# First loads of a stage issued in the stage in front, x and y kept on chip around the attention, store waits of two stages moved into their successors

**Trace summary.** How to read it: one execution, slowest core, us unless ns; L and a number is a source line. 1 busy time by engine, 2 the same in 40 slices (tenths; PEclk the granted TensorE clock), 3 DMA queues, 4 the chain that set the end, 5 groups by cost and what they waited for, 6 DMA issues and landing times. The chain is left out here.

```text
span 1762.8 us, 39069 instructions; the slowest of 8 cores (1745.5 to 1762.8 us)
## 1 busy us (share of the span) xinstructions
PE 1462.9 (83%) x16314; PEld 1060.1 (60%) x16416; DVE 1084.8 (62%) x1967; ACT 767.5 (44%) x1365; POOL 421.6 (24%) x320
## 2 busy tenths in 40 slices
PE   3898988999948679999999899987775799589678
PEld 2665666655525357777777777777664455266444
DVE  4887777877657266666666666666646442245442
ACT  4555665544444234454444544444332323344331
POOL 0212212210026243333333333322311122100011
PEclk8999999999979869999999999998987799689789
DMA  6263444465664333222222222223452810450350
GB/s 177 99 185 127 144 136 136 137 190 189 221 223 147 122 86 87 74 74 74 74 81 79 79 81 80 80 73 98 128 146 86 258 68 20 131 184 13 114 179 26
DMA packets 137895, 207.40 MB, mean 118 GB/s; under 512 B 59228, under 2 KB 63404, under 8 KB 137720
## 3 DMA queue, kind: packets, MB, share of 16 engines
q1 hardware_dynamic: 137720, 204.90, 37.9%
HBM read 145.96 MB, written 58.90 MB: 116 GB/s over the span
## 5 line engine op out<-in xcount | busy, mean ns | idle before, releaser
L1806 ACT CAST a_tu<-a_pm 128x512 f16<-128x512 f32 x192 | 113.2, 590 | 230.9 <-PE a_pu L1492 230.4
L607 POOL TENSOR_TENSOR a_rn<-a_ss,a_minus_half 128x8 f32<-128x8 f32 x34 | 82.8, 2436 | 400.7 <-DVE a_ss L681 400.7
L777 PE MATMUL a_pk<-a_wk,a_mix_high 128*128 128x512 f32 x272 | 150.3, 553 | 21.9 <-DVE a_wk_low L817 18.5
L2012 DVE TENSOR_TENSOR a_sc<-a_psc,masks 128x512 f32<-128x512 f32 x128 | 82.4, 685 | 113.5 <-PE a_psc L1450 95.0
L1936 POOL TENSOR_TENSOR a_sc<-a_sc,masks 128x512 f32<-128x512 f32 x64 | 93.4, 1460 | 234.8 <-DVE a_sc L2012 234.8
L1490 PE MATMUL a_pm<-a_tu,a_mp 128*128 128x64 f16 x1536 | 120.3, 196 | 29.6 <-DVE a_mp L2052 29.6
L2052 DVE TENSOR_TENSOR a_mp<-a_pm,masks 128x512 f16<-128x512 f32 x192 | 124.4, 680 | 25.1 <-PE a_pm L1480 24.9
L1490 PEld LDWEIGHTS a_pm<-a_tu,a_mp 128*128 128x128 f16 x1536 | 101.3, 99 | 58.3 <-DVE a_mp L2052 41.9
L1492 PE MATMUL a_pu<-a_mp,a_tu 128*128 128x64 f16 x1536 | 119.2, 195 | 0.0
L1806 ACT CAST a_tu<-a_pu 128x512 f16<-128x512 f32 x192 | 114.9, 599 | 0.0
L778 PE MATMUL a_pk<-a_wk,a_mix_low 128*128 128x512 f32 x272 | 108.5, 399 | 0.0
(11 more groups left out here) (524 smaller groups left out, 4060.8 us busy)
## 6 DMA issues: line engine op xcount, KB each, us to landing
factors<-a_stage SPq DMA_DIRECT2D x110, 256.0 KB, 3.0
a_wr<-in_a_w_in SPq DMA_DIRECT2D x8, 2048.0 KB, 10.8
a_xs<-in_x_tiles SPq DMA_DIRECT2D x20, 516.0 KB, 5.5
tok_b<-a_bh SPq DMA_DIRECT2D x34, 256.0 KB, 3.5
tok_k<-a_kh SPq DMA_DIRECT2D x34, 256.0 KB, 4.1
a_fac_a<-factors SPq DMA_DIRECT2D x16, 512.0 KB, 4.0
a_fac_t<-factors SPq DMA_DIRECT2D x16, 512.0 KB, 4.4
a_fac_k<-factors SPq DMA_DIRECT2D x16, 512.0 KB, 5.3
```

Source lines behind the costliest of these rows:

```text
L607: nc.gpsimd.tensor_tensor(rn[:, :], ss[:, :], minus_half[:, :].to_broadcast([P, HH]), ALU.pow).then_inc(rn_ready, 1)
L777: nc.tensor.matmul(out, high[:, j, :], w_high[:, j, cols], start=(j == 0), stop=False)
L1806: last = nc.scalar.copy(half_cols(tu[t % 2][:, group[g], i, :], b, i), src)
L2012: nc.vector.tensor_tensor(sc[:, 0:2 + t % 2:1 + t % 2, 4 * q + e:4 * q + 4:2, :], psc[e][:, :].rearrange("p (i n c) -> p n i c", i=2, n=2) ...
```

**Old kernel.**

- median of 3 runs: 1767.64 us (1764.16 to 1810.84)
- the profiled execution's own time: 1764.51 us
- its span on the slowest core (core 2): 1762.8 us
- spans of the 8 cores: 1745.5 to 1762.8 us
- PE, PEld, DVE, ACT, POOL busy: 83%, 60%, 62%, 44%, 24% of the span
- mean granted TensorE clock: 0.929
- data moved: 207.4 MB, mean 118 GB/s

**Task.**

```python
# layer 0 (16 heads of 64)
xr, xw, xk, xv, xa, xg = (x + (xprev - x) * mu[j] for j in range(6))
r, k, v, gate = xr @ w_in[0], xk @ w_in[1], xv @ w_in[2], silu(xg @ w_in[3])
...                                            # decay w_t, iclr a_t, kk_t from low-rank products
def step(S, inp):                              # one token
    sa = einsum('bhvk,bhk->bhv', S, -kk_t)
    S = S * w_t + sa (x) (kk_t * a_t) + v_t (x) k_t
    return S, einsum('bhvk,bhk->bhv', S, r_t)
out = ((groupnorm(o) * gn_g + gn_b + bonus) * gate) @ w_out
# layer 1
k, v = layer_norm(x, kv_ln_g, kv_ln_b) @ w_kv
q, gate = x @ w_in[:, :1024], silu(x @ w_in[:, 1024:])
out = (sink_softmax_attention(q, k, v) * gate) @ w_out
# tail of both layers
x = layer_norm(ALPHA * x + out, ln_g[i], ln_b[i])
x = x + sigmoid(x @ ple_w_gate[i]) * (p[i] @ ple_w_proj[i])
```

**Patch.** Five hand-overs between stages are changed.

- **1 to 2.** SP issues, ahead of the stores of stage 1's last half (`store_unit(T, 1)`), the first x tile of stage 2 (516 KB) and its first four pieces (512 KB each). The store waits leave the end of stage 1; in stage 2 each of SP, ACT, POOL and DVE has them in its own queue. The mixing constants `mu` stay on chip from stage 1 on.
- **2 to 3.** In its third tile stage 2 issues the three factor tiles of stage 3's tile 0, once the buffers they share are free. Stage 2's store waits move into stage 3, on four engines.
- **3 to 4.** Stage 3 issues y of tiles 0 and 1, three pieces, x and p of tile 0, behind waits for the cut of `w_out`, and ahead of its last store of `mixed`. In stage 4 the turn of the packed sample rows (`s_turn(1)`) goes behind the first product, and ACT cuts the three pieces ahead of `s_take(1)`.
- **4 to 5.** Stage 4 issues the first four pieces of stage 5. The rows of x stay in the buffers `z1`, `z0`; stage 5 no longer loads them, nor the sample's.
- **5 to 6.** Stage 5 issues the first three pieces of stage 6. Its result y stays in its buffers: neither stored to `gated` nor waited for nor loaded. x of stage 6 is still loaded.

```diff
@@ phase_a1, SP
+            sp.wait_ge(low_filled, TILES)
+            sp.wait_ge(k_filled, UNITS)
+            sp.dma_start(fed.x[:, :, :], io["x_tiles"][PRE]).then_inc(fed.x_loaded, 16)
+            for k in range(HB):
+                load_ahead(sp, fed.rooms[k], blocks(io["a_w_in"][0, 2]), k, halves[0], fed.pieces[k])
             store_unit(T, 1)
             sp.wait_ge(out_sems["shift"], 32)
-            for h in range(2):
-                sp.wait_ge(bk_stored[h], 32 * TILES)
...
-            for g in range(4):
-                sp.wait_ge(stage_stored[g], 32 * stores_of(g, TILES))
@@ WeightCuts.load
+            if n < self.ahead:
+                continue
@@ phase_a2: SP, ACT, POOL, DVE
-            sp.dma_start(mu[:, :, :], io["mu_cols"]).then_inc(mu_loaded, 16)
+            early.wait_for_stores(sp)
-            load_x(0)
...
             cuts.take_high(act, 0, range(3))
+            early.wait_for_stores(act)
             high_and_rough(0, (V,))
...
+            early.wait_for_stores(pool)
...
             mix(0, (V,))
+            early.wait_for_stores(dve)
             cuts.take_low(dve, 0)
...
+                if t == TILES - 1:
+                    for k in (V, G):
+                        sp.wait_ge(mix_ready[k], TILES)
+                    sp.wait_ge(v_stored[1], 16)
+                    for dst, kind, loaded in ((scored.a, A_, scored.a_loaded), (scored.t, B_, scored.bk_loaded), (scored.k, K_, scored.bk_loaded)):
+                        sp.dma_start(dst[:, :, :], io["factors"][rows(0), kind, :, :]).then_inc(loaded, 16)
@@ phase_a3: SP, DVE (ACT and POOL wait in the same way)
-            load_a(0)
-            load_scored(0)
+            gates_out.wait_for_stores(sp)
             load_x(0)
...
                 if c == T - 1:
+                    sp.wait_ge(y_stored, 32)
+                    sp.wait_ge(x_filled, T)
+                    sp.wait_ge(cuts.low_ready, NB)
+                    sp.dma_start(ahead.of["y0"][:, :], io["mixed"][rows(0), :]).then_inc(ahead.y_loaded[0], 16)
+                    for k in range(3):
+                        load_ahead(sp, ahead.rooms[k], io["ple_w_gate"][0].rearrange("(j p) n -> p j n", p=P), k, slice(0, HALF), ahead.pieces[k])
...
-            nc.vector.memset(st[:, :, :], 0.0).then_inc(zeroed, 1)
             for i in range(3):
                 nc.vector.tensor_copy(mp[i][:, :, :], ...).then_inc(mp_set, 1)
+            gates_out.wait_for_stores(dve)
+            nc.vector.memset(st[:, :, :], 0.0).then_inc(zeroed, 1)
@@ phase_out
-            load_y(0, 0)
-            s_load_y()
-            cuts.load(sp, 0, range(2))
-            load_xp(0, 0)
+            sp.wait_ge(s_zeroed, 2 if shared else 1)
+            if shared:
+                s_load_y()
+            else:
+                load_xp(0, 0)
             s_load_xp()
-            cuts.load(sp, 0, range(2, 4))
-            load_y(1, 1)
+            cuts.load(sp, 0, range(3, 4))
...
+                if t == n_tiles and fed:
+                    sp.wait_ge(z_ready, 2 * n_tiles)
+                    sp.wait_ge(turn_filled, turned(n_tiles - 2, "y1"))
+                    for k in range(HB):
+                        load_ahead(sp, fed.rooms[k], blocks(io["b_w_in"][0]), k, halves[0], fed.pieces[k])
@@ phase_b, SP
-            for t in range(N):
-                sp.dma_start(x[t], io["x1"][rows(t + HALO), :]).then_inc(x_loaded[t], 16)
...
-                sp.dma_start(io["gated"][rows(t + HALO), :], y[t % 2][:, :]).then_inc(y_stored[t % 2], 16)
...
+            sp.wait_ge(y_ready, 2)
+            sp.wait_ge(gate_filled, 2 * N)
+            for k in range(3):
+                load_ahead(sp, ahead.rooms[k], io["ple_w_gate"][1].rearrange("(j p) n -> p j n", p=P), k, halves[0], ahead.pieces[k])
```

More of the change, by code:

```diff
@@ L237, in phase_a1 @@
             parts.append((high, low, rough))
+        dT = [sb(f"dT{i}", [P, NB, P]) for i in range(2)]
+        xs = [sb("xs0", [P, NB, P + 1]), later_x]
+        mix_r = sb("mix_r", [P, NB, P])
+        par = sb("par", [P, 3, D])
         hidden = sb("hidden", [RANK, 2, P])
@@ L255, in phase_a1 @@
         ss, rn = sb("ss", [P, HH]), sb("rn", [P, HH])
-        stage = [sb(f"stage{i}", [P, HB, P]) for i in range(4)]
         bank = lambda name: ctx.enter_context(nc.psum_tensor("a1_" + name, [P, 512], F32))
@@ L789, with __init__ @@
     PIECES = HB
-    def __init__(self, nc, sem, parts, room):
+    def __init__(self, nc, sem, parts, room, loaded=None):
         self.nc, self.parts, self.room = nc, parts, room
-        self.loaded = [sem(f"piece_loaded{i}") for i in range(len(room))]
+        self.ahead = len(room) if loaded else 0
+        self.loaded = loaded or [sem(f"piece_loaded{i}") for i in range(len(room))]
         self.high_ready, self.low_ready = sem("cut_high"), sem("cut_low")
@@ new lines, with __init__, wait_for_stores @@
+class GateStores:
+    def __init__(self, held):
+        self.v, (self.gmul, self.gadd, self.sample) = [held.sem(f"v_stored{i}") for i in range(2)], (held.sem(n + "_stored") for n in ("gmul", "gadd", "sample"))
+    def wait_for_stores(self, eng):
+        eng.wait_ge(self.v[0], 32)
+        eng.wait_ge(self.v[1], 16)
+        eng.wait_ge(self.gmul, 16 * (T - PRE))
+        eng.wait_ge(self.gadd, 16 * (T - PRE))
+        eng.wait_ge(self.sample, 16 * 3 * GROUPS)
+class ScoredAhead:
+    def __init__(self, held):
+        self.k, self.t, self.a = (held.view(f"fac_{n}", 4 * D * i, [P, NB, P]) for i, n in enumerate("kta"))
+        self.a_loaded, self.bk_loaded = held.sem("fac_a_loaded"), held.sem("bk_loaded")
@@ new lines, with __init__ @@
+OUT_ORDER = [("y0", "y1", "x1", "x0", "z1", "z0", "pT0", "sig", "c"),
+             ("y0", "y1", "sig", "x1", "x0", "z0", "pT0", "c", "z1")]
+class OutAhead:
+    def __init__(self, held, name, order, extra=None):
+        self.of, at = dict(extra or {}), 0
+        for n in order:
+            shape = [P, PLE // P, P] if n == "pT0" else [P, D]
+            if n not in self.of:
+                self.of[n] = held.view(f"{name}_{n}", at, shape)
+            at += 4 * int(np.prod(shape[1:]))
+        self.rooms = [self.of[n] for n in ("sig", "c", "z1")]
+        self.pieces = [held.sem(f"{name}_piece{i}") for i in range(3)]
+        self.y_loaded, self.xp_loaded = None, None
+        if extra is None:
+            self.y_loaded, self.xp_loaded = [held.sem(f"{name}_y_loaded{i}") for i in range(2)], held.sem(name + "_xp_loaded")
@@ L842, in phase_a2 @@
         wg, wg_low = weight_parts(nc, "a2_wg", arena)
-        par = sb("par", [P, 2, D])
-        mu = sb("mu", [P, 6, NB])
-        xs = [sb(f"xs{i}", [P, NB, P + 1]) for i in range(2)]
+        sb("from_a1", [P, X_BYTES // 4 + HB * D])
+        piece, second_v, gmul, gadd = fed.rooms
         dT = sb("dT", [P, NB, P])
@@ L2371, in phase_out @@
     n_tiles = HALO + OWN - base
-    source = io["mixed" if shared else "gated"]
+    source = io["mixed"]
     with ExitStack() as ctx:
@@ L2383, in phase_out @@
         w_gate, w_gate_low = sb("w_gate", [P, NB, D], FP22), sb("w_gate_low", [P, NB, D], BF16)
+        sb("ahead", [P, 8 * D + PLE])
+        of = ahead.of
+        x, y, z = ([of[f"{n}{i}"] for i in range(2)] for n in ("x", "y", "z"))
+        sig, c = of["sig"], of["c"]
         if shared:
@@ L2421, in phase_out @@
         y_high, y_rough, z_high, z_rough = (sem(n) for n in ("y_high", "y_rough", "z_high", "z_rough"))
-        y_loaded = [sem(f"y_loaded{i}") for i in range(2)]
-        xp_loaded = [sem(f"xp_loaded{i}") for i in range(2)]
+        y_loaded = ahead.y_loaded
+        xp_loaded = [ahead.xp_loaded if shared else sem("xp_loaded0"), sem("xp_loaded1")]
         turn_filled, turn_taken = sem("turn_filled"), sem("turn_taken")
@@ L2900, in step @@
                     s_combine()
-            for room in (s_x, s_z):
+            for room in (s_x, s_z) if shared else (s_x,):
                 nc.vector.memset(room, 0.0).then_inc(s_zeroed, 1)
@@ L2944, in phase_b @@
         wg, wg_low = sb("wg", [P, NB, D], FP22), sb("wg_low", [P, NB, D], BF16)
-        near = sb("near", [P, N, 2 * P])
-        sink, neg_sink = sb("sink", [P, 4, 2, 2]), sb("neg_sink", [P, 4, 2, 2])
+        sb("from_out0", [P, HB * D])
+        y, gate = fed.rooms[0:2], fed.rooms[2:4]
         x_all = sb("x", [P, NB * USED])
-        x = [x_all[:, i * D:(i + 1) * D] for i in range(N)]
         qT = x_all[:, :].rearrange("p (j c) -> p j c", c=USED)
```

193 lines of the change are left out of this document (104 added, 89 removed).

**Effect.** The kernel now needs 1.5% less time.

The changed kernel takes 1737.9 us (median of 4 runs, 1734.3 to 1744.6) against 1767.1 us: a ratio of 0.985, 95% interval 0.983 to 0.987. (One of the four runs behind 1767.1, at 1810.8 us, was in the chip's slower state; the other three have a median of 1766.6.) It is faster by 1.5%, inside the 2% that the prediction took as the bound of what can be told from no change. The profiled execution took 1739.4 us, its slowest core 1737.7 (before: 1764.5 and 1762.8). The mean of the eight cores' spans fell from 1753.4 to 1724.3 us, by 29.1.

A forecast was written before the change was run, and what follows sets the result against it. PE was taken as nearly always busy between gaps of 76 us in all; 4.0 - 0.5 + 7.1 + 5.3 + 5.0 + 7.3 = 28.2 us off 1764.5 gave 1736 us, 8 in 10 from 1727 to 1746.

The forecast's parts named there:

- Stage 1 to 2: Hand-over into stage 2: early x and pieces start PE 4.9 us earlier, piece 4 2.4; gain 4.0 us, bounds 0 to 11.5.
- Hidden anyway: Rival: weight pieces pace stages 2 and 5, so stage 2 gives 0, stage 5 at most 2; about 19 us, chance 0.20.
- the prediction's own signs of being wrong: A stage whose start has moved ends where it ended, or stage 2's pieces arrive later than PE asks for them.
- The extra waits: Store waits now on four engines in stages 2 and 3, costing some 0.3 and 0.2 us: minus 0.5.
- Stage 2 to 3: Hand-over into stage 3: no store wait, early factors, PE's scores at once, DVE held by ACT's three matrices; gain 7.1 us.
- Stage 3 to 4: Hand-over into stage 4: early loads let PE turn y at 1366.9 in place of 1372.19; gain 5.3 us.
- the prediction's sign: Stage 4's turn of y comes within 0.3 us of the stage's first instruction, its length otherwise kept.
- Stage 4 to 5: Hand-over into stage 5: turn of x 3.4 us earlier, weights set the pace; gain 5.0 us, at most 6.3.
- Stage 5 to 6: Hand-over into stage 6: y kept on chip, not stored, awaited or loaded, and three early pieces; gain 7.3 us.
- More than 2%: Rival: loads and stores share the engines, stores land almost as early, stage 2 gains 10 us; about 38 us, chance 0.22.
- the fourth rival: Loads issued ahead but behind waits ending only with the stage, possible at 5 to 6; costs 2 us, inside the range.
- Slower: Rival: fewer pauses lower stage 3's granted clock; 28 us eaten at 0.90, 1780 us at 0.88; chance 0.04.

The follow-up runs named there:

- run 1: Changed kernel with stage 2's x, s_x and first four weight pieces issued at its start again, behind the wait for stage 1's stores: 1738.1 us, ratio 0.985.
- run 7: Changed kernel with ScalarE's rough copies of the sample rows moved ahead of piece 6's last cuts and row tile 1's high halves: 1733.9 us, ratio 0.984.
- runs 10, 11: Changed kernel with SP's wait for stage 2's stores back at that stage's end (10), or factor loads back at stage 3's start (11): 1736.2 and 1741.1 us.
- run 12: Changed kernel with the early loads of stage 4, four pieces of stage 5 and three of stage 6 issued at their stages' starts again: 1746.3 us.
- run 2: Changed kernel with stage 1's last nine stores put ahead of the five early loads on SP's queue: 1735.0 us, ratio 0.984.
- run 9: Against runs 6: four pieces issued behind the engines' meeting, ahead of the store wait; ACT makes mix V's halves behind its first piece, not third: 1730.3 us.
- runs 6: Changed kernel, stage 1 ending x, stores, pieces; stage 2 with pieces 4 to 7, mix G and sample rows' rough copies moved earlier: 1730.6 us, ratio 0.980.

**Why the prediction was right, and where it was not.**

**The sum.** 28.2 us were forecast; the medians differ by 29.3, the means of the cores by 29.1, the profiled executions by 25.1 (their slowest cores). 1736 against 1737.9. That the total came so close is in part luck. By the table one term was 3.6 us too large (1 to 2), two were 1.2 and 1.6 too small (4 to 5, 5 to 6), and 1.4 us came from stage 1, which was not in the sum.

**Stage 1 to 2 was the mis-sized step.** "I take 4.0 us, between the two"; it measured 0.4, next to the lower bound of 0, and undoing it (run 1) moved the end of the stage by 1.0. Two terms were off. The start: "The stage itself begins near 501" left out that SP joins the meeting only when its nine stores and five loads are issued, so DVE began 7.5 us after PE's end (mean; 8.4 on core 5) and not 5.4; it cost nothing here, because the stores landed at 14.6 (forecast 13.7) and held the rest back, and the pause came out at 18.1 (forecast 17.4). The other term decided. Piece 4 was issued 15.9 us after PE's end against 17.5 before (means), 1.6 earlier and not 2.4; piece 5 landed at 24.6 against 24.8, and the last piece at 46.4 against 47.3. So the chain of pieces moved by about 1 us, and PE's earlier start ended in waits. That was the rival *Hidden anyway*, true for stage 2. What I did not see is where the chain meets PE. It does so at the copy of the sample rows, which needs no weights, but stood behind them on ACT (run 7). The wait was in the trace of before. One of the prediction's own signs of being wrong came true here: a stage whose start has moved (by 4.3 us) ended where it ended (within 0.4). The Trainium skill's formula of 2.0 us plus bytes over 436 GB/s ("DMA: Bandwidth & Descriptors", section "Anatomy of one DMA"), which the prediction set beside its own pace, is fitted there to DMAs issued through GpSimd, and all DMAs here are SP's; the fastest of the three windows in the last section has 400 GB/s.

**The extra waits** (minus 0.5) were not measured alone.

**Stage 2 to 3** was right in size, 7.1 against 6.1 in the pause and 7.3 with the stage, and its halves are 3.2 and 3.6 us (runs 10, 11). One step was wrong. PE did not take "the first scores at once": its first matmul waited for DVE's a_st, made behind DVE's own copies. The first score on DVE stood 10.2 us after PE's end of stage 2, where 16.3 was before (means). It was not ACT's third matrix that it waited for, which was ready at 8.8, but PE: the score came 2.2 us behind PE's first matmul in both kernels. So the path was another than the one in the sum, and that the size came out near 7.1 is partly luck.

**Stage 3 to 4**: 5.3 against 4.2 in the pause and 5.0 with the stage; the loads alone are 4.8 (run 12). The pause now ends with the meeting, and on core 5 the turn of y came 0.04 us behind the stage's first instruction, as the prediction's sign has it.

**Stage 4 to 5**: the start 3.9 us earlier (forecast 3.4), 6.2 in all (5.0, at most 6.3). The reason given, that the weights set the pace and the early pieces carry the rest, is shown for the last gate piece: it came 5.8 us earlier than before, and 2.3 of these go when the pieces are not early (run 12). For the end of the stage it stays open: without them it was 2.0 us later in the mean, which is within its scatter. The pause shrank with x kept on chip and its store no longer awaited; which of these two did more was not run.

**Stage 5 to 6**: 7.4 us in the pause against 7.3, with the pause untouched by the weights, as forecast; y is what is left, though keeping it was not undone by itself. The stage behind the pause gave 1.5 us more, which the sum did not have, and the early weights are about that much (run 12).

**The other rivals.** *More than 2%* did not come: stores did queue behind the loads (run 2). *Hidden anyway* was right for stage 2 alone: stage 5 kept its gain. Issued ahead but behind waits that end only with the stage, the fourth rival, is not what happened from 5 to 6: the pieces went out until 1640.17, 6.3 us before y was done (core 5). *Slower* did not come: stage 3 was granted 0.95 where it had 0.94.

```profile
609.00:1345.00 736.00, 644.65 (x11664) 533.25 (x11662) 480.07 (x866) 326.17 (x596) 245.35 (x170) 0.95 0.31 89
```

**What to carry to other kernels.**

Before a stage's start is moved, follow its rows on to the next wait of the busy engine: if that wait is for something else, fix it first. Here one copy moved up on ScalarE gave 5 us inside its stage, and without it the early loads gave 1 us at most. And a first load issued early is still not read until the engines have met, nor used while an engine on its way stands behind something else: with one weight piece ahead of mix V on ScalarE, and not three, PE started some 3 us earlier (run 9, by the reading of its rows). Four issues moved behind the meeting brought VectorE's start from 7.8 to 4.5 us after PE's end; no run shows what that is worth alone.

**What the runs showed of the hardware.**

A wait in PE's stream can cost more than its length, and the same wait need not. Without a wait the 64 matmuls of the sample rows took 3.66 us on every core of run 7, at a granted clock of 1.00. In the changed kernel they stood behind waits of 2.4 to 4.0 us: on two cores they still took 3.66 us, behind 3.0 us of waiting, and on the other six 5.1 to 6.5 us, at 0.55 to 0.71. Five loads of together 2.63 MB in front of the stores delayed their landing by 5 to 6 us; between 494 and 503 the changed kernel moved 341 to 400 GB/s, near the 398 of the earlier trace rows:

```profile
494.00:497.00 3.00, 0.00 (x0) 0.00 (x0) 0.00 (x0) 0.00 (x0) 0.00 (x0) 0.51 1.00 385
497.00:500.00 3.00, 0.00 (x0) 0.00 (x0) 1.39 (x2) 1.45 (x2) 0.00 (x0) 0.50 1.05 400
500.00:503.00 3.00, 0.00 (x0) 0.00 (x0) 2.03 (x8) 1.49 (x2) 0.00 (x0) 0.50 1.08 341
```

Left open: what the early loads of stage 2 would be worth with the sample copy moved up. That pair was not run; between runs 6 and 9, with the copy moved up in both, 3.3 us at the start were 1.7 at the end.
